# First loads in one queue, modulation blocks taken one by one, x transposed before it is modulated, and attention scores in tiles of 384 keys

**Trace summary.** The page is one execution under the profiler, slowest core; times in us unless marked ns, Lnnn a source line. Parts: engine busy times, 40 slices in busy tenths (PEclk is TensorE's granted clock), DMA queues, the critical chain, the costliest instruction groups (busy, mean ns, idle before and its releaser), DMA issues.

```text
span 1605.7 us, 16374 instructions
## 1 busy us (share of the span) xinstructions
PE 1400.2 (87%) x6439; PEld 779.0 (49%) x6439; DVE 443.4 (28%) x795; ACT 329.9 (21%) x673; POOL 170.0 (11%) x268
## 2 busy tenths in 40 slices
PE   2899999888688877878788749999999999999998
PEld 0445456644454444444444324445445476874443
DVE  1200226714411111111111160213442265332211
ACT  2110005502000000000000031143445512110211
POOL 0000000020411111111111110001111032100000
PEclk9999999999689999999999959999999999999999
DMA  8765220003399999999999661111111101003100
GB/s 353 313 256 214 100 84 21 1 10 131 94 373 427 426 426 426 426 427 425 425 427 427 278 268 52 53 53 53 53 53 53 52 1 53 1 1 113 45 13 39
DMA packets 30996, 298.85 MB, mean 186 GB/s; under 512 B 8813, under 2 KB 9509, under 8 KB 13158
## 3 DMA queue, kind: packets, MB, share of 16 engines
q1 hardware_dynamic: 19296, 274.74, 41.9%
q0 software_dynamic: 6304, 12.68, 2.1%
q10 hardware_dynamic: 5350, 10.81, 1.8%
HBM read 294.45 MB, written 13.18 MB: 192 GB/s over the span
## 4 chain that ended last, share of the span: by engine, by line
PE 65%; DMA 23%; DVE 6%; ACT 3%; issue 2%; POOL 1%; POOLq 0%; SPq 0%; DVEq 0%; ACTq 0%
DMA ring<-in_w_up 20%; PE ps L1324 13%; PE ps L1246 8%; PE ps L1224 4%; PE ps L1588 3%; PE ps L1329 3%; PE ps L1134 3%; PE ps L1100 3%; PE ps L1423 3%; PE ps L1374 2%; PE ps L1560 2%; PE ps L1078 2%; PE ps L1156 2%; DMA ring<-in_w_ada 1%; PE ps L1041 1%
## 5 line engine op out<-in xcount | busy, mean ns | idle before, releaser
L1246 PE MATMUL ps<-ring,arena 128*64 128x256 f32 x2048 | 253.4, 410 | 58.4 <-DMA ring<-in_w_up 57.5
L1246 PEld LDWEIGHTS ps<-ring,arena 128*64 128x64 f32 x2048 | 163.5, 148 | 161.0 <-issue 104.2
L1324 PE MATMUL ps<-arena,ring 128*128 128x512 f32 x512 | 225.8, 598 | 1.6 <-ACT arena L880 1.6
L1324 PEld LDWEIGHTS ps<-arena,ring 128*128 128x128 f32 x512 | 98.3, 192 | 125.7 <-issue 123.8
L1258 PE MATMUL ps<-ring,arena 128*64 128x512 f32 x512 | 119.9, 609 | 25.2 <-issue 25.2
L841 ACT ACTIVATE arena<-ps 128x256 f32<-128x256 f32 x32 | 12.3, 384 | 443.2 <-PE ps L1246 443.2
L1258 PEld LDWEIGHTS ps<-ring,arena 128*64 128x64 f32 x512 | 41.1, 139 | 83.3 <-issue 83.3
L1829 DVE TENSOR_TENSOR arena<-arena,ps 128x256 f32<-128x256 f32 x32 | 13.5, 422 | 221.8 <-ACT arena L845 221.8
L597 POOL DMA_INDIRECT experts_results<-arena x34 | 34.7, 1021 | 378.1 <-DVE arena L1840 377.5
L1224 PE MATMUL ps<-ring,arena 128*128 128x512 f32 x128 | 57.9, 614 | 0.8 <-DVE arena L1708 0.8
L1423 PE MATMUL ps<-arena,ring 128*128 128x512 f32 x128 | 57.4, 592 | 0.0
(11 more groups left out here) (349 smaller groups left out, 1784.5 us busy)
## 6 DMA issues: line engine op xcount, KB each, us to landing
ring<-in_w_gate SPq DMA_DIRECT2D x32, 2048.0 KB, 20.8
ring<-in_w_up SPq DMA_DIRECT2D x32, 2048.0 KB, 22.4
ring<-in_w_down SPq DMA_DIRECT2D x32, 2048.0 KB, 22.2
ring<-in_w_in SPq DMA_DIRECT2D x16, 2048.0 KB, 7.9
ring<-in_w_ada SPq DMA_DIRECT2D x12, 2048.0 KB, 15.6
ring<-in_w_out SPq DMA_DIRECT2D x4, 2048.0 KB, 8.3
arena<-experts_results POOLq DMA_DIRECT2D x4, 1024.0 KB, 7.9
arena<-in_x ACTq DMA_DIRECT2D x2, 1024.0 KB, 23.2
```

Of the source, the lines that this page charges most:

```text
L1246: mm = pe.matmul(ps[64 * c:64 * c + 64, b, 0:256], xeT[:, u, k % 4, 64 * (k // 4):64 * (k // 4) + 64], w[:, k, 256 * c:256 * c + 256], sta ...
L1324: mm = pe.matmul(bank(b), w[:, k, c * P:(c + 1) * P], h3T[:, k, :], start=k == 0, stop=k == KD - 1)
```

**Starting point.**

- median of 3 runs: 1609.13 us (1609.08 to 1609.32)
- the profiled execution: 1607.44 us, span 1605.7 us
- TensorE busy: 1400.2 us (87%)
- VectorE busy: 443.4 us (28%)
- ScalarE busy: 329.9 us (21%)
- the chain that ended last: TensorE 65%, DMA 23%, VectorE 6%, ScalarE 3%
- first projection L1078 starts at: 50.66 us
- first attention scores L1156 start at: 236.09 us
- output projection L1224 starts at: 331.16 us

**Computes.**

```python
mod = silu(c) @ w_ada + b_ada          # sh1, sc1, gt1, sh2, sc2, gt2; the same for c_ctx
h  = rms_norm(x, g_mix_norm) * (1 + sc1) + sh1
hc = rms_norm(ctx, g_mix_norm) * (1 + csc1) + csh1
q, k, v, f = split(h @ w_in)           # 4 heads; q and k hold two maps of 64 each
kc, vc = hc @ w_in[:, k and v columns] # 256 further keys
q, k = rope(q), rope(k)
for each head, for each block of 128 queries:
    s = q_m @ concat(kc_m, k_m).T / 8  # for m = 0, 1: 128 x 768 scores
    p = softmax(s)
    o = (p[0] - lam * p[1]) @ concat(vc, v)
    o = rms_norm(o, g_subln) * (1 - lambda_init)
x = x + gt1 * (concat(o, fourier_mix(f)) @ w_out)
```

**Modification.** All loads that come first go through SyncE's queue: c, x, the context, the tables, then the ring. Each modulation block of the first round is multiplied when it has come, with its eight row groups spread over the four column groups (four partial sums); a matmul with a folded identity adds the partial sums while it turns them into columns. x and the context are transposed ahead of the gains and modulated in SBUF; the first projection waits piece by piece. In attention the 768 keys lie as two halves of 384 on the two halves of the partitions, with the queries of a map on both halves: a tile has, for each map, two matmuls over 64 rows and 384 keys. Outputs of successive heads alternate between two PSUM banks, and the norm of a head is done in smaller pieces, later.

```diff
-        qz = at(4096, H, 2, S)
-        kT = at(8192, H, NKEY)
+        qd = at(4096, H, 2, S)
+        kd = at(8192, H, 2, NKEY // 2)
...
+        parts = at(20480, 2, 512)
+        fold = at(21504, 32)
...
+            sp.dma_start(c2, a["both_c"]).then_inc(sem("c_in"), 16)
+            for n in range(2):
+                sp.dma_start(xc[:, 2 * n:2 * n + 2, :], a["x"][:, 2 * n:2 * n + 2, :]).then_inc(sem(f"x_in_{n}"), 16)
+            sp.dma_start(xc[:, NT:NT + NC, :], a["ctx"]).then_inc(sem("ctx_in"), 16)
+            sp.dma_start(sq, t["squares"][:, 0:6, :]).then_inc(sem("tables_in"), 16)
+            sp.dma_start(wf.rearrange("p (g d) -> p g d", g=H), a["w_fourier"]).then_inc(sem("tables_in"), 16)
             for n, src in enumerate(before_moe()):
-                if n == B_F:
-                    sp.wait_ge(sem("ctx_in"), 16)
+                if n == 1:
+                    sp.wait_ge(sem("vector_step"), VECTOR_STEP["modr_zero"] + 1)
+                    b_ada = a["b_ada"].rearrange("o (r j n) -> (o j) r n", j=4, n=512)
+                    for m in range(2):
+                        sp.dma_start(modr[m:P:32, :, :], b_ada).then_inc(sem("tables_in"), 16)
+                    sp.dma_start(modr[2:2 + 33:32, 0, :], a["g_mix_norm"].rearrange("o (j n) -> (o j) n", n=512)).then_inc(sem("tables_in"), 16)
+                    for w, name in enumerate(("lambda_q1", "lambda_k1", "lambda_q2", "lambda_k2")):
+                        sp.dma_start(lamv[0:1, w, :], a[name]).then_inc(sem("tables_in"), 16)
...
-            act.dma_start(c2[:, 0, :], a["c"][0].rearrange("(p k) -> p k", k=KD)).then_inc(sem("c_in"), 16)
-            act.dma_start(c2[:, 1, :], a["c_ctx"].rearrange("(p k) -> p k", k=KD)).then_inc(sem("c_in"), 16)
-            act.dma_start(sq, t["squares"][:, 0:6, :]).then_inc(sem("tables_in"), 16)
...
-            act.dma_start(xc[:, NT:NT + NC, :], a["ctx"]).then_inc(sem("ctx_in"), 16)
...
+            for k in range(KD):
+                act.wait_ge(sem("ctx_turned"), k + 1)
+                nc.scalar.copy(hcT[:, k, :], bank(6 + k % 2, CTX)).then_inc(sem("hcT"), 1)
+            act.wait_ge(sem("vector_step"), VECTOR_STEP["gains"] + 2)
+            act.wait_ge(sem("hcT"), KD)
+            for k in range(KD):
+                nc.scalar.activation(hcT[:, k, :], hcT[:, k, :], ACT.Identity,
+                                     scale=gain[:, 1, k:k + 1], bias=mhc[:, k // 4, k % 4, 1:2]).then_inc(sem("hcT_modulated"), 1)
+            act.wait_ge(sem("block_in_4"), 16)
+            act.dma_start(dft_seq, t["dft_seq"]).then_inc(sem("more_tables_in"), 16)
             act.dma_start(rope, t["rope"]).then_inc(sem("more_tables_in"), 16)
             act.dma_start(gsub, a["g_subln"].rearrange("o d -> d o")).then_inc(sem("more_tables_in"), 16)
-            act.dma_start(dft_seq, t["dft_seq"]).then_inc(sem("more_tables_in"), 16)
-
-
-            act.wait_ge(sem("vector_step"), VECTOR_STEP["gains"] + 2)
-            for k in range(KD):
-                act.wait_ge(sem("ctx_turned"), k + 1)
-                nc.scalar.activation(hcT[:, k, :], bank(5 + k % 3, CTX), ACT.Identity,
-                                     scale=gain[:, 1, k:k + 1], bias=mhc[:, k // 4, k % 4, 1:2]).then_inc(sem("hcT"), 1)
...
-                    nc.scalar.copy(kT[:, n - H, 0:CTX], bank(4 + n % 2, CTX)).then_inc(sem("kc"), 1)
+                    for m in range(2):
+                        nc.scalar.copy(kd[0:HD, n - H, m, 0:CTX], ps[HD * m:HD * m + HD, 4 + n % 2, 0:CTX]).then_inc(sem("kc"), 1)
...
-                        nc.scalar.activation(ex[:, i % 2, m, :], banks(2 * m, NKEY), ACT.Exp, bias=nmax[:, m:m + 1],
+                        nc.scalar.activation(ex[:, i % 2, m, :].rearrange("p (z n) -> p z n", z=2), ps[:, 2 * m:2 * m + 2, 0:NKEY // 2], ACT.Exp, bias=nmax[:, m:m + 1],
                                              accum_out=zsum[:, 2 * (i % 2) + m:2 * (i % 2) + m + 1]).then_inc(sem("exps"), 1)
-                    if q == 2 and h >= 1:
-                        act_subln(act, h - 1)
                     if i >= 2:
                         act_prT(act, i - 2)
+                    if q == 2 and h >= 1:
+                        act_squares(act, h - 1, (0, 1))
+                    if q == 3 and h >= 1:
+                        act_squares(act, h - 1, (2, 3))
+                        act_subln(act, h - 1)
             act_prT(act, H * NT - 2)
             act_prT(act, H * NT - 1)
...
+            def ada_block(j):
+
+                arrived(B_ADA0 + j)
+                for k in range(KD):
+                    mm = pe.matmul(ps[32 * (k % 4):32 * (k % 4) + 32, j, :], cs[:, k, :], block(B_ADA0 + j)[:, k, :], start=k < 4, stop=k >= 4)
+                used(mm)
+
+            def turn_mod(j):
+
+                pe.wait_ge(sem("ada_parts"), j + 1)
+                for q in range(4):
+                    pe.matmul(ps[:, j, 32 * q:32 * q + 32], parts[:, j % 2, q * P:(q + 1) * P], fold, start=True, stop=False)
+                    mm = pe.matmul(ps[:, j, 32 * q:32 * q + 32], modr[:, 0, q * P:(q + 1) * P], IDENT[:, 32 * j:32 * j + 32], start=False, stop=True)
+                mm.then_inc(sem("mod_turned"), 1)
+
+            def turn_inputs(ks_):
+
+                for k in ks_:
+                    if k >= 2:
+                        pe.wait_ge(sem("hT"), k - 1)
+                        pe.wait_ge(sem("hcT"), k - 1)
+                    for n in range(NT):
+                        mm = pe.transpose(ps[:, 4 + k % 2, n * P:(n + 1) * P], xc[:, n, k * P:(k + 1) * P], IDENT)
+                    mm.then_inc(sem("x_turned"), 1)
+                    for n in range(NC):
+                        mm = pe.transpose(ps[:, 6 + k % 2, n * P:(n + 1) * P], xc[:, NT + n, k * P:(k + 1) * P], IDENT)
+                    mm.then_inc(sem("ctx_turned"), 1)
+
             pe.wait_ge(sem("vector_step"), VECTOR_STEP["silu_c"] + 1)
-            ada_round(B_ADA0, 0)
-            pe.wait_ge(sem("mod_rows"), 1)
-            pe.wait_ge(sem("tables_in"), 144)
-            for q in range(4):
-                mm = pe.transpose(ps[:, 1, q * P:(q + 1) * P], modr[:, 0, q * P:(q + 1) * P], IDENT)
-            mm.then_inc(sem("tensor_step"), 1)
-
+            ada_block(0)
             pe.wait_ge(sem("tables_in"), 144)
             pe.matmul(bank(2), COS, wf, start=True, stop=True)
             pe.matmul(bank(3), SIN, wf, start=True, stop=True).then_inc(sem("tensor_step"), 1)
-
             pe.wait_ge(sem("vector_step"), VECTOR_STEP["normed"] + NT + NC)
+            turn_inputs(range(4))
+            turn_mod(0)
+            ada_block(1)
+            turn_inputs(range(4, KD))
+            turn_mod(1)
             pe.wait_ge(sem("vector_step"), VECTOR_STEP["wcs"] + 2)
-            for k in range(KD):
-                if k >= 3:
-                    pe.wait_ge(sem("hT"), k - 2)
-                for n in range(NT):
-                    mm = pe.transpose(ps[:, 2 + k % 3, n * P:(n + 1) * P], xc[:, n, k * P:(k + 1) * P], IDENT)
-                mm.then_inc(sem("x_turned"), 1)
-                if k >= 3:
-                    pe.wait_ge(sem("hcT"), k - 2)
-                for n in range(NC):
-                    mm = pe.transpose(ps[:, 5 + k % 3, n * P:(n + 1) * P], xc[:, NT + n, k * P:(k + 1) * P], IDENT)
-                mm.then_inc(sem("ctx_turned"), 1)
+            for j in (2, 3):
+                ada_block(j)
+                turn_mod(j)
             arrived(B_F)
-            pe.wait_ge(sem("hT"), KD)
             for g in range(H):
                 if g >= 2:
                     pe.wait_ge(sem("fT"), g - 1)
                 for k in range(KD):
+                    if g == 0:
+                        pe.wait_ge(sem("hT_modulated"), k + 1)
                     mm = pe.matmul(bank(g % 2), block(B_F)[:, k, g * P:(g + 1) * P], hT[:, k, :], start=k == 0, stop=k == KD - 1)
                 mm.then_inc(sem("f_mm" if g < H - 1 else "blocks_used"), 1)
...
-                    lq = qz[:, h, m, q * P:(q + 1) * P]
-                    pe.matmul(bank(2 * m), lq, kT[:, h, 0:512], start=True, stop=True)
-                    pe.matmul(bank(2 * m + 1, NKEY - 512), lq, kT[:, h, 512:NKEY], start=True, stop=True).then_inc(sem("scores"), 1)
+                    for z in range(2):
+                        o = slice(HD * z, HD * z + HD)
+                        pe.matmul(bank(2 * m + z, NKEY // 2), qd[o, h, m, q * P:(q + 1) * P], kd[o, h, m, :], start=True, stop=True)\
+                            .then_inc(sem(f"scores_{z}"), 1)
...
-                if q == 0 and h >= 1:
-                    pe.wait_ge(sem("o_normed"), NT * h)
+                if q == 0 and h >= 2:
+                    pe.wait_ge(sem("mixa"), h - 1)
                 for k in range(KT):
-                    mm = pe.matmul(ps[:, 6, q * P:(q + 1) * P], prT[:, k, :], v[:, k, h * P:(h + 1) * P],
...
-                if i % NT == 2 and i > NT:
-                    turn_o(i // NT - 1)
+                if i % NT == 0 and i > NT:
+                    turn_o(i // NT - 2)
```

(135 more changed lines are left out.)

24 lines of the change are left out of this document (10 added, 14 removed).

**Predicted.** The prediction took the kernel as bound by the wait for modulation blocks before the first projection and by TensorE's score matmuls in attention: 13.5 + 8 - 2 = 19.5 us less, 1589.5 us, between 1581 and 1600 us.

**Effect.** Run time stayed within half a per cent, down by 0.37%.

The changed kernel takes 1602.55 us (median of 6 runs, 1599.51 to 1605.14) against 1608.69 us for the kernel before (6 runs, 1606.78 to 1609.32): ratio 0.9963, 95% interval 0.995 to 0.9976. It is faster by 6 us, a third of the 19.5 us that were forecast, and outside the range. The profiled execution of the changed kernel is the slowest of its six, 1605.14 us with a span of 1603.4 us.

The account below looks back on a forecast made before the run.

Parts of the forecast that it names:

- The direction: Whole kernel: faster by over 0.2% at chance 0.94, within 0.2% at 0.03, slower at 0.03.
- the two stages: Wait for modulation blocks ahead of the first projection, 13.5 us to gain; attention, 8 us to gain.
- The change moves most of this ahead of that block: Before the first projection: most of some 25 us of work behind the last modulation block would move ahead of it.
- 12 MB near 31 us: Load queue: about 12 MB by the third further modulation block, at no better than 371 GB/s, landing near 31 us.
- The 5 us behind the last block: Before the first projection: work left behind the last modulation block would fit into about 5 us.
- one copy, the turn, the gains: Work left behind the last modulation block, with a quarter of the matmuls: about 5 us in all.
- the 37 of the forecast: First projection would start near 37 us instead of 50.66 us, 13.5 us earlier.
- VectorE as the new limit: Attention: side-by-side score matmuls save TensorE up to 27 us, then VectorE limits; 8 us counted on.
- It is busy 50.5 of 74 us: Attention: VectorE's busy time, given as the reason it becomes the limit; 8 of 23 idle us counted on.
- The price ahead of attention: Ahead of attention: doubled writes of turned queries and keys cost about 2 us.

Follow-up runs that it names:

- the front part alone: Kernel before, with only loads in one queue, modulation blocks one by one and x turned unmodulated; attention as before: 1615.02 us against 1609.09 us.
- the attention part alone: Kernel before, with only 384-key halves on 64 rows, doubled query and key writes, alternating output banks and later norm: 1598.17 us against 1610.02 us.

**Why the prediction was wrong.**

**The direction and the two stages.** The change was forecast to be faster, by 13.5 us from an earlier first projection and 8 us from attention, less 2 us for more writes. It is faster by 6 us. The main cause of the miss: the front part costs 6 us instead of saving 13.5, because the new work ahead of the first projection stands one behind the other in TensorE's and VectorE's programs; moving six VectorE instructions up gave 8 us back. With the front part alone the kernel took 1615.02 us against 1609.09 before; with the attention part alone 1598.17 us against 1610.02.

**The step that failed: "The change moves most of this ahead of that block".** The forecast took it that norms, turns and the first modulation blocks would be done by the time the fourth block landed, at about 31 us, and that only 5 us of work would be left. The data came as reckoned: added up from the profile's DMA rates, 11.9 MB had moved by 31.5 us, where 12 MB near 31 us were forecast (at the 371 GB/s that it names they would take 32 us). After the first block, at 18.6 us, TensorE never waited for a load again. But the work was not done when its data was there. x and the context had come by 11.6 us and their scale was known at 14.5 us, yet VectorE's norms stood in its program behind the tables, a copy of the first block and the copies of the Fourier tables, and ran at 25.87 us. TensorE's turns of x waited 5.4 us for them, and the second to fourth block stood behind the turns, so the fourth was multiplied at 47.62 us. Moving the six norms up, and nothing else, started the projection at 46.75 us instead of 55.00 and brought the kernel to 1594.42 us. The 5 us behind the last block were not far off: it is 7.4 us in the changed kernel, 3.2 of them the block itself at a low clock.

**Work that was taken to be hidden: the turns of the modulation.** The forecast counted "one copy, the turn, the gains" behind the last block and nothing for the three turns ahead of it. Each of the four has eight float32 matmuls that take about 0.22 us apiece although they are only 32 columns wide. That is 7 us on TensorE's own queue, where the kernel before had 0.66 us of transposes. With the bias turned once and four matmuls to a turn, the projection started at 50.77 us, about 1.3 us of it through the clock; the kernel's time, 1600.5 us, does not set this apart from the changed kernel clearly. The Trainium skill, in "TensorE: Matmul & The Clock Gate", section "LDWEIGHTS (loading the stationary operand)", prices a weight load by the weights' columns, for 128 of them an estimated 107 ns. A float32 matmul has two such records here, and 0.22 us for the pair agrees with that in pace, though a single record lasts 0.19 us; that the loads set the pace was not shown.

**A term that was left out: the clock.** TensorE's new stretch is a string of waits and small matmuls, and the granted clock was 0.73, 0.59 and 0.50 of full speed in parts of it. The fourth block took 3.22 us (the second 1.85 at the full clock), and the projection 30.45 us instead of 27.72. The kernel before had such a part as well, 0.66 at 42 to 47 us, but its projection ran at the full clock. The first block took 3.64 us, and 1.92 with unused matmuls ahead of it; the profile shows a granted clock of 1.00 there, so what slowed it stays open, and the kernel before paid some of it too (8.59 us for its first round of blocks, 7.13 for the next). With matmuls of no use put into the waits the clock stayed at 1.00, and the kernel took 1594.76 us instead of 1602.55. The Trainium skill, in "TensorE: Matmul & The Clock Gate", section "Part 1: The HAM clock gate", ties the clock to how busy TensorE has been and names 1.2 and 2.4 GHz as its levels; the trace agrees, 0.50 in one stretch and 1.00 once the waits were filled.

With the norms moved up, the bias turned once and the waits filled, all at once, the projection started at 43.08 us and the kernel took 1588.39 us, about the 1589.5 that had been forecast. That the two agree is luck: attention gave 13 us instead of 8, and the projection started 7.6 us earlier than before the change instead of 13.5. From the first block to the projection it was then 24.3 us, nearly all of it TensorE's own work, 3.8 us of it the unused matmuls. Without these the start would be at best an estimated 39 us and not the 37 of the forecast: TensorE's queue sets it, not the arrival of the last block.

**Attention: right that it gains, too small, and the limit only half right.** Forecast were 8 us, with VectorE as the new limit. The stage went from 95.1 to 81.8 us, 13.3 us. The two 64-row matmuls of a map do run side by side: the scores of a tile take 1.60 us where the 128-row ones took 2.65. In an ordinary tile TensorE stays the limit, with 3.75 us instead of 4.64. "It is busy 50.5 of 74 us" was no argument for VectorE: its work in such a tile, two maxima of 0.95 us, one combination of 1.02 us and two short steps of 0.4 us together, comes to 3.3 us. But the norms of the heads add 0.5 us per tile on average, and there the chain does go through VectorE: it holds some 18 us of the stage's chain, most of them there, instead of 7 before. The turns behind the scores grew from 0.66 to 0.80 us. The Trainium skill, in "TensorEngine Tiling (Array Packing)", section "Key Properties", says that tiles work in parallel and that changing the tiling mode drains TensorE; the 1.60 us (half of 2.65 would be 1.32) and the 0.14 us on the turns are in line with both, though no run here measured the drain by itself.

**The price ahead of attention was right.** 2 us were counted for the doubled writes of turned queries and keys. From the end of the first projection to the first scores it is 160.0 us instead of 157.7, and so it is with one part of the change alone: 160.0 us with the new attention, 157.7 with the old. What was not counted lies behind it: TensorE is busy for only 1.4 of the 6.4 us ahead of the first scores, and the clock is then 0.50 from 245 to 260 us, where the kernel before had 0.66 for 5 us and 1.00 from there on. Attention gained its 13 us in spite of that; what a full clock there would add was not run.

**What to carry to other kernels.**

Data that comes earlier helps only if the engines' programs take it up earlier: go through each engine's instructions in order and ask, at each wait, what behind it could already run. Here six VectorE instructions a few lines too late cost 8 us, with what the clock lost through them, more than the whole change had gained. When work is cut into pieces so that it can follow its data, count the fixed work of a piece (a copy, a turn, a wait) as many times as there are pieces, and look at the granted clock of the engine that now works in short bursts. Where an engine is to become the limit, compare what the engines need for one pass of the loop, not their busy shares over the stage.

**What the hardware showed that was not expected.**

The clock fell in stretches where TensorE was hardly idle: 0.73 at 30 to 36 us with 6.00 of 6 us busy, after 5.3 us of idling. It is also not the same from run to run: with the same front part and the old attention, the fourth block took 1.90 us and the clock at 47 to 51 us was 1.00, where the profiled execution of the changed kernel had 3.22 us and 0.59.

The changed kernel's times spread over 5.6 us (1599.5 to 1605.1), those with the new front and the old attention over 6.8 us, those with the old front and the new attention over 0.8 us. The new front is not what makes this: the kernel before spread over 2.5 us beside the change, and over 5.7 and 8.0 us beside the later runs. Part of it lies in code that no run touched. The first projections of the second layer took 55.1 us, at a clock of 1.00, in five of the eight profiled executions, and 58 us in the other three, where the first 6 us ran at 0.50 to 0.52. So a difference of a few us between two single executions says little, and what sends an execution one way or the other stays open.

Matmuls that compute nothing made the kernel faster: 22 of them, for the most part in time that TensorE spent waiting anyway, took 7.8 us off.
